# The level products of an HGRN mixer: whole 128x128 blocks, or only the blocks that the masks keep

**Trace summary.** How to read it: one execution, slowest core, us unless ns; L and a number is a source line. 1 busy time by engine, 2 the same in 40 slices (tenths; PEclk the granted TensorE clock), 3 DMA queues, 4 the chain that set the end, 5 groups by cost and what they waited for, 6 DMA issues and landing times.

```text
span 2201.3 us, 38485 instructions
## 1 busy us (share of the span) xinstructions
PE 2084.1 (95%) x16303; PEld 1982.2 (90%) x16303; DVE 1439.4 (65%) x1740; ACT 966.0 (44%) x1093; POOL 215.9 (10%) x193
## 2 busy tenths in 40 slices
PE   5899999999988999999999899999999988999996
PEld 4899999987756999999999899999999878999976
DVE  3546687779778966777744654466765555776553
ACT  2433443343333644334434443345444635634541
POOL 1000000010022101001000000002310000330000
PEclk9999999999999999999999899999999998999998
DMA  9677868853232437888555345545433423543410
GB/s 327 237 274 271 275 211 291 297 165 97 88 99 82 170 113 247 293 290 283 192 191 190 121 163 184 187 154 173 136 115 107 143 69 104 178 131 116 134 58 20
DMA packets 270793, 383.85 MB, mean 174 GB/s; under 512 B 8441, under 2 KB 230727, under 8 KB 270679
## 3 DMA queue, kind: packets, MB, share of 16 engines
q1 hardware_dynamic: 246983, 293.59, 41.0%
q0 software_dynamic: 22288, 85.02, 11.0%
q10 hardware_dynamic: 1408, 3.59, 0.4%
HBM read 381.06 MB, written 1.11 MB: 174 GB/s over the span
## 4 chain that ended last, share of the span: by engine, by line
PE 81%; DVE 12%; ACT 3%; issue 3%; DMA 0%; SPq 0%; DVEq 0%; ACTq 0%
PE bank L690 22%; PE bank L691 21%; PE bank L692 21%; PE bank L1143 3%; DVE w_hl L1859 1%; ACT w_hl L1405 1%; PE bank L720 1%; DVE conv_acc L2187 1%; PE bank L755 1%; PE bank L740 1%; PE bank L767 1%; DVE e_long L2238 1%; DVE ada_acc L1932 1%; DVE scratch L1893 1%; PE bank L769 1%
## 5 line engine op out<-in xcount | busy, mean ns | idle before, releaser
L1859 DVE TENSOR_TENSOR w_hl<-raw,w_hl 128x2048 fp32r<-128x2048 f32 (+1 forms) x281 | 642.5, 2287 | 396.1 <-ACT w_hl L1405 396.0
L1405 ACT ACTIVATE w_hl<-raw 128x2048 fp32r<-128x2048 f32 (+1 forms) x281 | 532.3, 1894 | 218.1 <-PE bank L692 214.7
L690 PE MATMUL bank<-u_hl,w_hl 128*128 128x256 f32 x2080 | 590.9, 284 | 0.0
L691 PE MATMUL bank<-u_hl,w_hl 128*128 128x256 f32 x2080 | 586.3, 282 | 0.0
L692 PE MATMUL bank<-u_hl,w_hl 128*128 128x256 f32 x2080 | 586.0, 282 | 0.0
L690 PEld LDWEIGHTS bank<-u_hl,w_hl 128*128 128x128 f32 x2080 | 394.2, 190 | 8.5 <-issue 3.4
L691 PEld LDWEIGHTS bank<-u_hl,w_hl 128*128 128x128 f32 x2080 | 394.1, 189 | 0.0
L692 PEld LDWEIGHTS bank<-u_hl,w_hl 128*128 128x128 f32 x2080 | 393.9, 189 | 0.0
L690 PE MATMUL bank<-h_hi,w_hl 128*128 128x256 f32 x800 | 226.8, 283 | 4.0 <-DVE h_lo L1956 4.0
L691 PE MATMUL bank<-h_lo,w_hl 128*128 128x256 f32 x800 | 225.9, 282 | 0.0
L692 PE MATMUL bank<-h_hi,w_hl 128*128 128x256 f32 x800 | 225.8, 282 | 0.0
(11 more groups left out here) (405 smaller groups left out, 4059.7 us busy)
## 6 DMA issues: line engine op xcount, KB each, us to landing
ada<-in_ada_w POOLq DMA_DIRECT2D x72, 1024.0 KB, 7.0
raw<-in_w_in SPq DMA_DIRECT2D x60, 1024.0 KB, 5.2
raw<-in_ffn_w_gate SPq DMA_DIRECT2D x55, 1024.0 KB, 7.3
raw<-in_ffn_w_up SPq DMA_DIRECT2D x55, 1024.0 KB, 5.3
raw<-in_ffn_w_down SPq DMA_DIRECT2D x55, 1024.0 KB, 5.2
raw<-in_ssd_w_in SPq DMA_DIRECT2D x20, 1024.0 KB, 5.3
raw<-in_w_out SPq DMA_DIRECT2D x16, 1024.0 KB, 5.2
raw<-in_ssd_w_out SPq DMA_DIRECT2D x8, 1024.0 KB, 5.3
```

What stands on the lines that cost most here:

```text
L690: pe.matmul(out_, wh, xh, start=start, stop=False, skip_group_check=True)
L691: pe.matmul(out_, wh, xl, start=False, stop=False, skip_group_check=True)
L1405: nc.scalar.activation(whi[slot][:, 0:n], raw[slot][:, 0:n], ACT.Copy).then_inc(S["hi_done"], 1)
L1859: ve.tensor_tensor(wlo[slot][:, 0:n], raw[slot][:, 0:n], whi[slot][:, 0:n].bitcast(F32), ALU.subtract)\
```

**Old kernel.**

| what | value |
|---|---|
| time, median of 3 runs | 2203.77 us (2202.48 to 2207.8) |
| the profiled execution: its time, its span | 2203.0 us, 2201.3 us |
| TensorE matmul busy | 2084.1 us, 95% of the span |
| VectorE busy | 1439.4 us, 65% |
| ScalarE busy, GpSimd busy | 966.0 us, 215.9 us |
| chain that ended last, by engine | PE 81%, DVE 12%, ACT 3% |
| that chain from 1505 to 1640 us, by line | L690 25.9%, L692 25.5%, L691 25.4%, L1143 19.0%, L1247 2.9%, L1136 1.3%, all PE |
| level products (L1143) | 512 matmul instructions, 275 ns median |
| masked copies (L2406, VectorE) | 64, of 128x512, 726 ns median |

**Task.**

```python
def step(state, xs):
    q_, k_, v_, b_ = xs            # b_: cumulative sum of log_f in a chunk of 64
    o_inter = jnp.einsum('bhtk,bhkv->bhtv', q_ * jnp.exp(b_), state)
    diff = jnp.where(causal[:, :, None], b_[:, :, :, None, :] - b_[:, :, None, :, :], -jnp.inf)
    attn = jnp.einsum('bhtk,bhsk,bhtsk->bhts', q_, k_, jnp.exp(diff))
    o_intra = jnp.einsum('bhts,bhsv->bhtv', attn, v_)
    ...
```

**Patch.** The diagonal and the levels 16 to 1 keep only elements within 32x32 blocks on the diagonal of each 128x128 unit. They are now computed as four 32x32 products a unit, written to the partitions 0, 32, 64 and 96 of one bank, 32 columns a unit; one masked copy of 128x512 takes them into a new tile `attn_near`, and at the end four plain copies put that into `attn`. Level 64 keeps one 64x64 block a unit, level 32 two 32x32 blocks; both are computed alone and copied without a mask, two copies each. The bank of a level alternates. The tile `sums` moves by 256 bytes, and GpSimd zeroes `attn_near` as well as `attn`.

```diff
+        attn_near = over("attn_near", [P, H2 * TT, 32], 88 * KIB + 256)
...
+        NEAR = LEVELS.index(16)
+        LEVEL_BANK = {-1: 2, 0: 0, 1: 2, **{lev: lev % 4 for lev in range(2, NL)}}
+        KEPT = {-1: 1, 0: 0, 1: 2, 2: 2, **{lev: 1 for lev in range(NEAR, NL)}}
+        LEV_KEPT = {lev: sum(n for at, n in KEPT.items() if at < lev) for lev in range(-1, NL + 1)}
...
+                pool.memset(attn_near[:, :, :], 0.0).then_inc(S["attn_zero"], 1)
                 pool.memset(attn[:, :, :, :], 0.0).then_inc(S["attn_zero"], 1)
...
-                    pe.wait_ge(S["lev_kept"], 4 * (NL * l + max(i, 1)))
+                    pe.wait_ge(S["lev_kept"], LEV_KEPT[NL] * l + LEV_KEPT[i])
+                b0 = LEVEL_BANK[i]
...
                     for un in range(H2 * TT):
-                        h, tile = un // TT, un % TT
-                        t = slice(tile * P, (tile + 1) * P)
-                        m = pe.matmul(bank[un // 4][:, (un % 4) * P:(un % 4 + 1) * P], ka[:, h, t], qa[:, h, t],
-                                      start=True, stop=True)
+                        h, t0 = un // TT, un % TT * P
+                        if i == 1:
+                            m = pe.matmul(bank[b0 + un // 8][0:64, (un % 8) * 64:(un % 8 + 1) * 64], ka[:, h, t0:t0 + 64],
+                                          qa[:, h, t0 + 64:t0 + 128], start=True, stop=True)
+                        elif i == 2:
+                            for s0 in (0, 64):
+                                m = pe.matmul(bank[b0][s0:s0 + 32, un * 32:un * 32 + 32],
+                                              ka[:, h, t0 + s0:t0 + s0 + 32], qa[:, h, t0 + s0 + 32:t0 + s0 + 64],
+                                              start=True, stop=True)
+                        else:
+                            for s0 in range(0, P, 32):
+                                m = pe.matmul(bank[b0][s0:s0 + 32, un * 32:un * 32 + 32],
+                                              ka[:, h, t0 + s0:t0 + s0 + 32], qa[:, h, t0 + s0:t0 + s0 + 32],
+                                              start=True, stop=True)
                 m.then_inc(S["lev_done"], 1)
...
                     if i == AV_AT:
-                        pe.wait_ge(S["lev_kept"], 4 * len(LEVELS) * (l + 1))
+                        pe.wait_ge(S["lev_kept"], LEV_KEPT[NL] * (l + 1))
+                        pe.wait_ge(S["attn_done"], 4 * (l + 1))
...
-                which = NL - 1 if i < 0 else i - 1
-                for b in range(4):
-                    ve.copy_predicated(flat[:, 4 * b:4 * b + 4, :],
-                                       level_mask[:, which, :].unsqueeze(1).to_broadcast([P, 4, P]),
-                                       bank[b][:, :].rearrange("p (u q) -> p u q", u=4)).then_inc(S["lev_kept"], 1)
+                if i == 1:
+                    for b in range(2):
+                        ve.tensor_copy(flat[0:64, 8 * b:8 * b + 8, 64:128],
+                                       bank[b0 + b][0:64, :].rearrange("p (u q) -> p u q", u=8)).then_inc(S["lev_kept"], 1)
+                elif i == 2:
+                    for s0 in (0, 64):
+                        ve.tensor_copy(flat[s0:s0 + 32, :, s0 + 32:s0 + 64],
+                                       bank[b0][s0:s0 + 32, :].rearrange("p (u q) -> p u q", u=H2 * TT))\
+                            .then_inc(S["lev_kept"], 1)
+                else:
+                    which = NL - 1 if i < 0 else i - 1
+                    ve.copy_predicated(attn_near[:, :, :],
+                                       level_mask[:, which, 0:32].unsqueeze(1).to_broadcast([P, H2 * TT, 32]),
+                                       bank[b0][:, :].rearrange("p (u q) -> p u q", u=H2 * TT)).then_inc(S["lev_kept"], 1)
+                if i == NL - 1:
+                    ve.wait_ge(S["lev_kept"], LEV_KEPT[NL] * (l + 1))
+                    for s0 in range(0, P, 32):
+                        ve.tensor_copy(flat[s0:s0 + 32, :, s0:s0 + 32], attn_near[s0:s0 + 32, :, :])\
+                            .then_inc(S["attn_done"], 1)
```

More of the change, by code:

```diff
@@ L310, in two_block_kernel @@
         hid = over("cmp_hidden", [P, 2, 16], 89 * KIB + 512)
-        sums = over("soft_sums", [P, 64], 90 * KIB)
+        attn_near = over("attn_near", [P, H2 * TT, 32], 88 * KIB + 256)
+        sums = over("soft_sums", [P, 64], 90 * KIB + 256)
         o_h = over("o_hgrn", [P, H2, T], 16 * KIB)
@@ L373, in two_block_kernel @@
         make("pool_first", "pool_kept", "pool_done", "pool_cols")
-        make("proj_kept", "lev_diff", "lev_exp", "lev_ready", "lev_done", "lev_kept", "off_kept", "attn_zero", "lb_diff", "lb_exp",
+        make("proj_kept", "lev_diff", "lev_exp", "lev_ready", "lev_done", "lev_kept", "attn_done", "off_kept", "attn_zero", "lb_diff", "lb_exp",
              "hgrn_step_v", "hgrn_step_a", "scan_done", "av_done", "o_kept", "o_sq", "o_stat", "o_root", "o_recip", "o_rstd",
@@ L2040, in masks @@
                 ve.wait_ge(S["mask_in"], 16)
-                ve.tensor_copy(level_mask[:, :, :], mask_in[:, :, :]).then_inc(S["dve_step"], 1)
-                step()
+                for s0 in range(0, P, 32):
+                    ve.tensor_copy(level_mask[s0:s0 + 32, :, 0:32], mask_in[s0:s0 + 32, :, s0:s0 + 32])\
+                        .then_inc(S["dve_step"], 1)
+                    step()
                 ve.memset(fold_cols[:, :, 0], 1.0).then_inc(S["fold_cols"], 1)
@@ L2400, in keep_level @@
                 ve.wait_ge(S["lev_done"], (NL + 1) * l + i + 2)
+                flat = attn[:, :, :, :].rearrange("p h t q -> p (h t) q")
+                b0 = LEVEL_BANK[i]
                 if i < 0:
-                    ve.wait_ge(S["attn_zero"], l + 1)
-                flat = attn[:, :, :, :].rearrange("p h t q -> p (h t) q")
-                which = NL - 1 if i < 0 else i - 1
-                for b in range(4):
-                    ve.copy_predicated(flat[:, 4 * b:4 * b + 4, :],
-                                       level_mask[:, which, :].unsqueeze(1).to_broadcast([P, 4, P]),
-                                       bank[b][:, :].rearrange("p (u q) -> p u q", u=4)).then_inc(S["lev_kept"], 1)
+                    ve.wait_ge(S["attn_zero"], 2 * (l + 1))
+                if i == 1:
[14 more added lines that the diff above has]
+                    ve.wait_ge(S["lev_kept"], LEV_KEPT[NL] * (l + 1))
+                    for s0 in range(0, P, 32):
+                        ve.tensor_copy(flat[s0:s0 + 32, :, s0:s0 + 32], attn_near[s0:s0 + 32, :, :])\
+                            .then_inc(S["attn_done"], 1)
             for l in range(DEPTH):
```

**Outcome.** Faster: a run takes 1.1% less time than it did.

The changed kernel takes 2181.02 us (median of 4 runs, 2173.49 to 2182.2) against 2203.86 of before: a ratio of 0.9892, 95% interval 0.9876 to 0.9908. That is 22.8 us less.

What follows compares the result with a forecast made beforehand. TensorE was taken to bound the stage: 4.3 us gained a layer, 8.6 in all, less 4.5 for changes of array shape, net -4 us, gave 2200 us, 8 times in 10 between 2192 and 2217.

Steps and rivals of the forecast that it cites:

- the price of a strip product: Levels of four strips: 27 ns an instruction, 128 instructions, 3.47 us a level against 3.57; six give 0.6 us a layer.
- What bounds the stage: Between 1505 and 1640 us TensorE alone sets the time; cutting four masked copies to one on VectorE brings nothing.
- The other two forms: Level 64 (32 instructions) and level 32 (64 instructions) come to 1.73 us each and give 1.84 each, in each layer.
- The change of array shape: At the changed levels, small products among 128x128 ones cost 0.28 us a visit, 16 visits, 4.5 us back.
- The clock: Thin strips lower the clock in each of 12 strip levels, 2.4 us each: 2229 us; held less likely than not.

**Why the prediction missed the size.**

The prediction said 2200 us, within 2192 to 2217, and held no change beyond 0.3% for the likeliest case; measured was 2181.02, 22.8 us less than before. The direction of its sum was right, the size was not: one term, the price of a strip product, was nearly three times too high.

**What bounds the stage: right.** It said that only TensorE's time counts and that fewer masked copies bring nothing. With the copies changed and the products left whole, the kernel took 2201.60 us; with the products changed and VectorE kept as busy with copies as before (44.0 us against 41.5), 2180.53.

**The price of a strip product: the step that failed.** The prediction took 27 ns for an instruction of 32 weight columns, from conditioning sums early in the kernel that ran in four strips, and got 3.47 us a level against 3.57: next to no gain, 0.6 us a layer for six such levels. Those sums streamed 128 columns each. A whole product streams 128 columns in 0.112 us, and a quarter of that is 28 ns: the rate of four strips that stream at once. The prediction read it as the cost of the 32 weight columns, which the change does not reduce. Measured was 1.23 us a level, 9.6 ns an instruction, so six levels gave 14.0 us a layer. When the old products were cut into strips of 32 weight columns that still stream 128, a level took 3.63 us, 28.4 ns each: with the weight columns the same in both, the streamed columns make the difference.

**The main cause of the gain: four strips that work at the same time on a quarter of the columns.** With the very products of the changed kernel issued strip after strip, so that neighbours fall into the same strip, a level took 3.87 us instead of 1.23 and the kernel 2203.18 us, as if nothing had been changed. Neither the blocks left out nor the thin products give the gain without the order; nor does the order without the thin products, since the full-width strips took 2205.79. The Trainium skill ("TensorEngine Tiling (Array Packing)", Key Properties) says that tiles of the array work independently, and that different ones load weights and multiply in parallel; the trace agrees, 9.6 ns against 30.2. Its section Theoretical Speedup puts the most at four times for a dimension of 32 or less; a level here went from 3.87 us strip after strip to 1.23 side by side, 3.1 times.

**The other two forms** were mis-sized less: the level with 64x64 blocks was put at 1.73 us and took 2.01, the one with two 32x32 blocks a unit at 1.73 and took 1.14.

**The change of array shape: right in kind, too large.** It was put at 0.28 us for each of 16 visits, 4.5 us. The projection matmul right behind a strip level took 0.31 to 0.32 us in the chain where it otherwise takes 0.12, so 0.2 us each. But of the eight levels of a layer three are followed by a rope product, which changed the shape before as well; that leaves ten visits, 2.0 us.

**The clock: the feared case did not come.** The prediction's way to a slower kernel was that thin strips let the clock fall as 24-column products do. Over ten of the twelve strip levels the granted clock stayed at 1.00 (2.4 GHz); among the levels it fell to 0.50 (1.2 GHz) only in the 24-column products, as before, and the strip level right behind these ran at 0.50 in both layers. The price of 2.4 us for a strip level at half clock was too high as well: that level took 1.87 us instead of 1.23.

**Where the rest of the gain went.** At full clock the levels of a layer went from 28.6 us (8 x 3.57) to 10.5 (6 x 1.23 + 2.01 + 1.14), 18.0 less; the stretch from the scans to the values' product became 13.5 us shorter in the first layer, 13.2 in the second. In the first layer: some 1.0 us went back for the change of shape (5 x 0.2), 2.3 us into three waits that TensorE did not have before (0.8 for a copy by ScalarE, 0.3 for the new copies behind the last level, 1.2 with no releaser in the profile), and some 1.8 us because the half clock behind the 24-column products lasted some 14 us instead of some 10. That leaves 12.9 us, where 13.5 were measured. This account is read off the two traces and no run was made for its parts. The half clock at least is no mark of the strips: with the same products and the masked copies made four times over it lasted some 10 us in that place, with the copies alone changed some 3. Outside the two stretches the profiled execution took 5.9 us more than the one before, which is why its span is shorter by 20.8 us and not by 26.7. Of these, 3.6 us were lost ahead of the first level, where the granted clock was lower in two stretches (0.83 instead of 0.93 between 650 and 700 us, 0.76 instead of 0.90 between 750 and 800), a loss that differs from execution to execution.

**What to carry to other kernels.**

Before a measured price is moved to another form, ask which of its sizes set it: 27 ns for 32 weight columns and 128 streamed ones was a quarter of the streaming of a whole product, and a form that streams a quarter of the columns costs 9.6. When small blocks are packed into column strips, issue neighbours into different strips: here the order alone was worth 22 us, the whole gain. Work taken from an engine that the bound engine does not wait for (here 24.1 us of copies on VectorE) is worth next to nothing by itself.

**What the runs showed of the hardware that was not expected.**

Four 32-column strips took a new f32 instruction every 9.6 ns on the mean, weight load included, where a single strip took one every 30.2 ns. The Trainium skill ("TensorE: Matmul & The Clock Gate", under "Wait — 56ns, not 53.3ns?") states that start-to-start never falls below about 25 ns however few columns there are; in one strip that agrees with these runs (30.2 ns), across four strips it does not (9.6 ns), and the measurement decides. The half clock behind the first layer's 24-column products, which are the same in every kernel here, lasted some 10 us before the change, some 14 in the changed kernel, and some 3 with the copies alone changed.
